# An expert's gate and up weights loaded in four transfers by halves of the contraction, with a semaphore for each half

## The chip, the cores and the metric

The kernel runs on one core of one Trainium2 chip. The metric is the device time of one execution in microseconds (us); lower is better. Below, PE is the matrix engine (TensorE), PEld its weight loads, DVE the vector engine, ACT the scalar engine, POOL the GpSimd engine and SP the sync engine, which here does little but issue transfers (DMAs).

## The reference, cut to what matters

The reference is one decoder block for 512 tokens of width 1024: two attention mixers and an output projection, then a mixture of experts, then a gated embedding and a final norm. The change touches the mixture of experts. After its norm every token picks 8 of 64 experts and has, for each,

```
h   = silu(x @ w_gate[e]) * (x @ w_up[e])      # w_gate, w_up: 1024 x 256, float32
out = (h @ w_down[e]) * weight_of_the_pair     # w_down: 256 x 1024, float32
```

An expert's three matrices are 1 MB each, so 64 experts are 192 MB that must come from HBM once.

## The kernel before, in words

The front and the middle of the kernel (attention, output projection, router, shared expert) run to about 545 us of the profiled execution. The expert stage follows, to about 1108 us, and then a tail of about 83 us that adds the experts' rows up, applies the embedding gate and writes the output.

The expert stage is 42 steps. Each step fills the 128 rows of a tile with gathered tokens of one, two or more experts: a full step has one expert of 128 rows, a pair two experts of 64, a trio is two steps that hold three experts, 96 rows of a first and 32 of a shared one, then 96 of a second and 32 of the shared one. `steps` lists, for each step, the experts with their rows; `first_step` and `last_step` say where an expert comes and goes. All counts are fixed when the program is built; only which expert stands at a place is looked up at run time.

In a step PE works in this order (`experts_tensor`): the wait for the transposed tokens and, for each expert that is new in the step, for its weights; `gate_up_products` (L1444): for k = 0 to 7 of the contraction one product for each row group of the step against `gate_up[slot][:, :, k, :]`; the transposes of the next step's tokens (L1434); token lists (L937); the previous step's down products (L1468); the transposes of the hidden values (L1451).

The weights live in 6 slots. A slot's gate and up tile is `raw[b]`, 128 partitions of 2 x 2048 float32; partition p holds rows 8p to 8p+7 of each matrix, which lie together in HBM, 8 KB for each partition. SP issues the loads (`experts_sync`) in the fixed order `loads`: for every expert it first waits until the step that last used the slot has done its gate and up products (semaphore `e_gu`), then `load_gate_up` (L980) issues one transfer for w_gate and one for w_up, both on the slot's semaphore `s_raw`; the down matrix is loaded by `load_down` (L984) when the slot's down products are done (`e_dn`). All weights go through one queue, in the order of their issue. POOL gathers the tokens of the step after next and scatters the finished rows with indirect transfers through a second queue; both queues share the core's 16 DMA engines.

Behind the last weights SP loads what the tail needs: the embedding rows (`prow`, L1500), which PE transposes in the last step (L1570), and the tail's matrices. Then `overflow_*` handles experts with more tokens than their rows, in a loop whose count is read at run time; it is empty in the profiled execution.

Of the kernel before, what the change touches and what calls it, by code (L numbers as in the profile page):

```python
# [108 lines left out]
def build(nc, a, dbg=None):  # L109
# [8 lines left out]
    with ctx:  # L118
# [1406 lines left out]
        def experts_tensor(pe):  # L1525
# [23 lines left out]
            for s in range(NS):  # L1549
                pe.wait_ge(E["x_in"], 2 * s + 2)  # L1550
                for r, _, _, _ in steps[s]:
                    if first_step[r] == s:
                        pe.wait_ge(s_raw[slot_of[r]], 2 * landed_at[r])
                now = lists_in.get(s, [s + LEAD] if s + LEAD < NS else [])
                for n in now[:-2]:
                    list_rows(n)
                gate_up_products(s)
                for n in now[-2:-1]:
                    list_rows(n)
                if s + 1 < NS:  # L1560
                    move_rows(s + 1)
                for n in now[-1:]:
                    list_rows(n)
                for v in shared_in.get(s, []):
                    shared_down(pe, *v)
                if s == NS - 1:
                    pe.wait_ge(s_prow, 16)
                    for c in range(2):
                        for t in range(NT):
                            last = nc.tensor.transpose(bank[BX[c]][:, t * P:(t + 1) * P], prow[:, t, c * P:(c + 1) * P], ident)  # L1570
                    last.then_inc(T["turned"], 1)
                if s:
                    down(s - 1)
                pe.wait_ge(E["hid"], s + 1)
                hidden_transposes(E)
# [75 lines left out]

        V = {n: sem("v_" + n) for n in "oh list idx xg xt_pe xt_dve gate_up gu silu hid hT_pe hT down dn o_act stored".split()}
        s_tick2, s_tick3, s_tick5 = sem("s_tick2"), sem("s_tick3"), sem("s_tick5")
# [18 lines left out]
        def overflow_gpsimd(pool):  # L1672
            pool.wait_ge(M["tables"], 2)
            more = pool.value_load(ntot[0:1, 0:1], min_val=0, max_val=NOV)
            with pool.If(more > 0):
                for b in range(2):
                    pool.wait_ge(stored[b], 16 * ((NS + 1 - b) // 2))
                with pool.Fori(0, more) as j:
                    pool.wait_ge(V["idx"], j + 1)
# [4 lines left out]
                    pool.wait_ge(V["o_act"], j + 1)  # L1684
                    pool.sem_inc(s_tick2, 1)
# [4 lines left out]
        def overflow_tensor(pe):  # L1690
            pe.wait_ge(M["tables"], 2)
            more = pe.value_load(ntot[0:1, 0:1], min_val=0, max_val=NOV)
            with pe.If(more > 0):
# [4 lines left out]
                with pe.Fori(0, more) as j:  # L1698
                    r = pe.value_load(etab[0:1, bass.ds(j, 1)], min_val=0, max_val=NE - 1)
                    pe.wait_ge(V["oh"], j + 1)  # L1700
                    for t in range(NT):
                        last = nc.tensor.matmul(bank[BL][:, 0:LIST], onehot[:, t, :], tokw[:, r, t, :], start=t == 0, stop=t == NT - 1)
                    last.then_inc(V["list"], 1)
# [3 lines left out]
                    pe.wait_ge(V["xt_dve"], j + 1)  # L1707
# [3 lines left out]
                    last.then_inc(V["gu"], 1)  # L1711
                    pe.wait_ge(V["hid"], j + 1)
                    hidden_transposes(V)
                    pe.wait_ge(V["hT"], j + 1)
                    pe.wait_ge(V["down"], 16 * j + 16)
                    down_products(Wd[last6[4]], V)
                    pe.wait_ge(V["o_act"], j + 1)

        def overflow_vector(dve):
            dve.wait_ge(M["tables"], 2)  # L1720
            more = dve.value_load(ntot[0:1, 0:1], min_val=0, max_val=NOV)
            with dve.If(more > 0):
# [3 lines left out]
                with dve.Fori(0, more) as j:  # L1726
# [3 lines left out]
                    nc.vector.tensor_tensor(onehot, slotq.unsqueeze(1).to_broadcast([P, NT, CAP]),  # L1730
                                            posm[:, r, :].unsqueeze(2).to_broadcast([P, NT, CAP]), ALU.is_equal).then_inc(V["oh"], 1)
                    dve.wait_ge(V["list"], j + 1)
                    dve.sem_inc(s_tick5, 1)
# [4 lines left out]
                    dve.drain()  # L1738
                    nc.vector.tensor_copy(idx_v, place1[:, 0:1]).then_inc(V["idx"], 1)
                    nc.vector.scalar_tensor_tensor(out=dst_v, in0=place1[:, 0:1], scalar=8.0, in1=listed1[:, 2:3], op0=ALU.mult, op1=ALU.add)  # L1740
                    nc.vector.tensor_tensor(w_v, place1[:, 1:2], listed1[:, 5:6], ALU.add)
                    dve.wait_ge(V["xt_pe"], 2 * j + 2)
                    for half in range(2):
                        last = nc.vector.tensor_copy(xgT[:, 4 * half:4 * half + 4, :], psv(BX[half], 4, P))
                    last.then_inc(V["xt_dve"], 1)
                    dve.wait_ge(V["silu"], j + 1)
                    nc.vector.tensor_tensor(hid, hid, bank[BH][:, EH:2 * EH], ALU.mult).then_inc(V["hid"], 1)
                    dve.wait_ge(V["hT_pe"], j + 1)
                    nc.vector.tensor_copy(hT, psv(BT2, 2, P)).then_inc(V["hT"], 1)
                    dve.wait_ge(V["dn"], j + 1)  # L1750
                    for half in range(2):
                        last = nc.vector.tensor_scalar(osb[0][:, 512 * half:512 * half + 512], bank[BO[half]][:, :], w_v, None, ALU.mult)
                    last.then_inc(V["o_act"], 1)
                    dve.wait_ge(V["stored"], 16 * j + 16)

        def overflow_scalar(act):
            act.wait_ge(M["tables"], 2)
            more = act.value_load(ntot[0:1, 0:1], min_val=0, max_val=NOV)
            with act.If(more > 0):
                act.wait_ge(E["hT_pe"], NS)  # L1760
                with act.Fori(0, more) as j:
                    act.wait_ge(V["gu"], j + 1)
                    nc.scalar.activation(hid, bank[BH][:, 0:EH], ACT.Silu).then_inc(V["silu"], 1)
                    act.wait_ge(V["hid"], j + 1)

# [255 lines left out]
```

## Time and profile before

| | us |
|---|---|
| median of 3 runs (1192.21 to 1193.77) | 1193.7 |
| the profiled execution | 1193.37 |
| its span in the trace, first instruction to last | 1191.6 |
| PE busy in the span | 1117.1 (94%) |
| DVE, ACT, POOL busy | 464.4, 280.7, 281.8 |
| DMA moved | 305.68 MB, mean 257 GB/s |
| issue to landing, median: w_gate, w_up, w_down | 18.8, 25.2, 29.3 |

Times in the rows are microseconds from the start of the span unless marked ns. "Share" of a DMA queue is the time that its packets took, over the time of all 16 DMA engines; it can exceed 100% by a little where records of packets overlap. A packet is one contiguous piece that one DMA engine moves. MB in the answers on DMA is a million bytes; KB and MB in the sizes of transfers are powers of two. The granted clock of PE is given as a share of its full speed.

### The profile page before, as it was taken

The page shows a single profiled execution, that of the slowest core. Times are in us where ns is not written, and L with a number is a line of the kernel's source. Part 1 is how long each engine was busy: PE and PEld are TensorE (multiplying, and loading weights), DVE is VectorE, ACT ScalarE, POOL GpSimd, SP SyncE. Part 2 cuts the span into 40 slices and gives each one's busy share as a digit, 9 for nine tenths or more (in the row PEclk, how much of TensorE's full clock was granted, in tenths as well). Part 3 has the DMA queues.
Part 4 walks back from the last instruction along what each step waited for, and adds up shares of the span by engine and source line. Part 5 has one row for each costly group of instructions (what it writes and reads, how often), then busy time and mean ns, then how long its engine had stood idle before and what let it go on. Part 6 is the DMA issues. An engine that isn't in the chain of part 4 may idle for free.

```text
span 1191.6 us, 19011 instructions
## 1 busy us (share of the span) xinstructions
PE 1117.1 (94%) x7562; PEld 651.0 (55%) x7563; DVE 464.4 (39%) x1041; ACT 280.7 (24%) x638; POOL 281.8 (24%) x213
## 2 busy tenths in 40 slices
PE   6999999999998989989999899999998989989796
PEld 5888787767766879554433334334343333433374
DVE  5145655554546633553224312212221111111786
ACT  5023333343336220010111111111111111111623
POOL 5522525333234420000111111211211111110032
PEclk9999999999998989979999999999999989999898
DMA  9911222221114313738999999999999999998761
GB/s 300 240 44 37 73 53 71 54 56 52 54 54 124 89 51 110 299 145 367 380 422 421 423 407 422 421 419 416 407 419 406 409 411 406 409 392 314 322 292 70
DMA packets 117785, 305.68 MB, mean 257 GB/s; under 512 B 21657, under 2 KB 79681, under 8 KB 91713
## 3 DMA queue, kind: packets, MB, share of 16 engines
q1 hardware_dynamic: 105568, 270.88, 59.4%
q0 software_dynamic: 12128, 33.57, 7.0%
q8 instruction: 61, 1.00, 0.3%
q14 instruction: 28, 0.22, 0.1%
HBM read 288.69 MB, written 26.21 MB: 264 GB/s over the span
## 4 chain that ended last, share of the span: by engine, by line
PE 74%; DMA 13%; issue 6%; SPq 3%; DVE 2%; POOLq 1%; ACT 1%; POOL 1%; DVEq 0%; ACTq 0%
PE bank L1444 19%; PE bank L457 16%; DMA sb_gate_up<-in_w_up 12%; PE bank L1468 8%; PE bank L1064 4%; PE bank L1052 4%; PE bank L466 3%; PE bank L490 3%; PE bank L521 3%; PE bank L1089 3%; PE bank L1434 2%; PE bank L503 2%; SPq L980 2%; PE bank L1033 1%; PE bank L541 1%
## 5 line engine op out<-in xcount | busy, mean ns | idle before, releaser
L1444 PE MATMUL bank<-sb_gate_up,sb_xgT 128*32 128x512 f32 (+2 forms) x2144 | 309.2, 616 | 20.9 <-DMA sb_gate_up<-in_w_up 20.9
L1444 PEld LDWEIGHTS bank<-sb_gate_up,sb_xgT 128*32 128x32 f32 (+2 forms) x2144 | 96.3, 120 | 201.8 <-issue 198.5
L457 PE MATMUL bank<-sb_x_hl,sb_w_hl 128*128 128x512 f32 x768 | 200.1, 404 | 1.3 <-DVE sb_x_hl L581 1.3
L457 PEld LDWEIGHTS bank<-sb_x_hl,sb_w_hl 128*128 128x128 f32 x768 | 137.3, 188 | 45.0 <-issue 15.6
L1468 PE MATMUL bank<-sb_down,sb_work 128*32 128x512 f32 (+2 forms) x1072 | 153.0, 595 | 1.4 <-ACT sb_work L1639 0.6
L1515 POOL DMA_INDIRECT expert_rows<-sb_rows_out,sb_work x42 | 43.3, 1030 | 460.1 <-DVE sb_rows_out L1587 460.1
L241 POOL TENSOR_TENSOR sb_w_hl<-sb_r,sb_w_hl 128x1024 fp32r<-128x1024 f32 x54 | 131.6, 2441 | 60.2 <-ACT sb_w_hl L1172 46.0
L1597 DVE TENSOR_TENSOR sb_work<-sb_work,bank 128x256 f32<-128x256 f32 x42 | 17.8, 423 | 281.3 <-ACT sb_work L1633 281.3
L1633 ACT ACTIVATE sb_work<-bank 128x256 f32<-128x256 f32 x42 | 16.2, 387 | 308.4 <-PE bank L1444 308.4
L1468 PEld LDWEIGHTS bank<-sb_down,sb_work 128*32 128x32 f32 (+2 forms) x1072 | 46.4, 116 | 76.3 <-issue 73.1
L235 POOL CAST sb_w_hl<-sb_r 128x1024 fp32r<-128x1024 f32 x35 | 37.7, 1076 | 202.7 <-PE bank L457 157.7
L769 ACT ACTIVATE sb_h<-sb_h,sb_small 128x128 f32<-128x128 f32 (+3 forms) x96 | 53.4, 558 | 132.6 <-DVE sb_small L659 132.6
L659 DVE CUSTOM_DVE_ANT_0 sb_h<-bank,sb_bias 128x128 f32<-128x128 f32 (+3 forms) x96 | 43.3, 489 | 103.7 <-PE bank L490 102.6
L1587 DVE TENSOR_SCALAR sb_rows_out<-bank,sb_work 128x512 f32<-128x512 f32 x42 | 31.5, 751 | 128.3 <-PE bank L1468 128.3
L1624 ACT ACTIVATE sb_rows_out<-bank,sb_work 128x512 f32<-128x512 f32 x42 | 28.9, 688 | 158.7 <-PE bank L1468 158.7
L973 POOL DMA_INDIRECT sb_xg<-xn_rows,sb_work x42 | 43.1, 1027 | 77.2 <-DVE sb_work L966 48.1
L1434 PEld LDWEIGHTS bank<-sb_cst,sb_xg 128*128 128x128 f32 x336 | 40.9, 193 | 30.8 <-issue 30.7
L1064 PE MATMUL bank<-sb_w_hl,sb_x_hl 128*128 128x256 f32 x384 | 48.5, 290 | 5.6 <-DVE sb_x_hl L1219 5.6
L1064 PEld LDWEIGHTS bank<-sb_w_hl,sb_x_hl 128*128 128x128 f32 x384 | 48.0, 199 | 6.0 <-issue 6.0
L779 ACT COPY sb_work<-bank 128x128 f32<-128x128 f32 (+4 forms) x104 | 40.4, 437 | 38.1 <-PE bank L503 33.0
L1434 PE MATMUL bank<-sb_cst,sb_xg 128*128 128x128 f32 x336 | 48.0, 286 | 0.0
L688 DVE TENSOR_SCALAR sb_h<-sb_h,sb_small 128x128 f32<-128x128 f32 (+3 forms) x96 | 44.4, 505 | 3.7
(253 smaller groups left out, 1263.1 us busy)
## 6 DMA issues: line engine op xcount, KB each, us to landing
sb_gate_up<-in_w_gate SPq DMA_DIRECT2D x64, 1024.0 KB, 18.8
sb_gate_up<-in_w_up SPq DMA_DIRECT2D x64, 1024.0 KB, 25.2
sb_down<-in_w_down SPq DMA_DIRECT2D x64, 1024.0 KB, 29.3
sb_r<-in_w_in SPq DMA_DIRECT2D x34, 512.0 KB, 3.8
sb_rows<-expert_rows SPq DMA_DIRECT2D x6, 2048.0 KB, 16.3
sb_r<-in_w_out SPq DMA_DIRECT2D x8, 512.0 KB, 3.9
sb_rows<-expert_rows SPq DMA_DIRECT2D x4, 1024.0 KB, 7.9
sb_h<-in_x SPq DMA_DIRECT2D x4, 512.0 KB, 5.1
```

Of the source, the lines that this page charges most:

```text
L241: nc.gpsimd.tensor_tensor(w6_hl[:, slot, 1], raw_at[buf], w6_hl[:, slot, 0].bitcast(F32), ALU.subtract).then_inc(s_split, 1)
L457: last = nc.tensor.matmul(out[:, :], w6_hl[:, slot_at[n], zw, k, :], x_hl[:, zx, k, :], start=k + i == 0, stop=k == KD - 1 and i == 2)
L659: nc.vector.tensor_tensor_reduce(out=sc[:, i % 3, hh, 0:n_of(u)], in0=bank[BS[hh]][:, 0:n_of(u)], in1=bias[:, u["pair"] % 2, hh, S - n_of( ...
L688: nc.vector.tensor_scalar(sc[:, i % 3, hh, 0:n_of(u)], sc[:, i % 3, hh, 0:n_of(u)], c[:, hh:hh + 1], None, ALU.mult).then_inc(F["scaled"], 1)
L769: nc.scalar.activation(sc[:, i % 3, hh, 0:n_of(u)], sc[:, i % 3, hh, 0:n_of(u)], ACT.Exp, scale=-1.0, bias=minus_max[:, i % 4, hh:hh + 1], ...
L973: nc.gpsimd.indirect_dma_start(out=xg[s % 2], out_offset=None, in_=xn2_d, in_offset=bass.IndirectOffsetOnAxis(ap=idx[:, s:s + 1], axis=0), ...
L1052: last = nc.tensor.matmul(bank[2 * (m % 4) + i][:, :], w6_hl[:, SLOT_OF[m], zw, k, :], x_hl[:, zx, k, :], start=k % 4 + j == 0, stop=k % 4 ...
L1064: last = nc.tensor.matmul(bank[t][:, (q % 2) * 256:(q % 2 + 1) * 256], x_hl[:, zx, k, t * P:(t + 1) * P], w6_hl[:, lo:lo + 2, zw, k, :], s ...
L1434: last = nc.tensor.transpose(bank[BX[half]][:, (k % 4) * P:(k % 4 + 1) * P], rows[:, k, :], ident)
L1444: last = nc.tensor.matmul(bank[BH][rows, :], xgT[:, k, rows], gate_up[slot_of[r]][:, :, k, :], start=k == 0, stop=k == KD - 1)
L1468: last = nc.tensor.matmul(bank[BO[i]][rows, :], hT[:, c, rows], Wd[slot_of[r]][:, c, i * 512:(i + 1) * 512], start=c == 0, stop=c == 1)
L1515: nc.gpsimd.indirect_dma_start(out=rows_d, out_offset=bass.IndirectOffsetOnAxis(ap=dst[:, s:s + 1], axis=0), in_=osb[s % 2], in_offset=Non ...
```

## The change

`load_gate_up` issues four transfers where it issued two. The first two bring columns 0 to 1023 of each partition's 2048 (the contraction's k = 0 to 3) of w_gate and of w_up, on the old semaphore `s_raw`; the other two bring columns 1024 to 2047 (k = 4 to 7) on a new semaphore `s_raw_too`. Each partition's piece is 4 KB instead of 8 KB. PE's wait moves from ahead of the step into `gate_up_products`: ahead of k = 0 for the first half, ahead of k = 4 for the second half. The number of matmuls and their order are the same.

```diff
-        s_raw = [sem(f"s_raw{b}") for b in range(NSLOT)]
+        s_raw, s_raw_too = [sem(f"s_raw{b}") for b in range(NSLOT)], [sem(f"s_raw_too{b}") for b in range(NSLOT)]
...
         def load_gate_up(sp, e, r):
 
-            for i, n in enumerate(("w_gate", "w_up")):
-                sp.dma_start(raw[slot_of[r]][:, i, :], a[n][0].rearrange("e (p k) n -> e p (k n)", k=KD)[e]).then_inc(s_raw[slot_of[r]], 16)
+            for half, landed_half in ((0, s_raw), (1, s_raw_too)):
+                cols = slice(1024 * half, 1024 * half + 1024)
+                for i, n in enumerate(("w_gate", "w_up")):
+                    sp.dma_start(raw[slot_of[r]][:, i, cols], a[n][0].rearrange("e (p k) n -> e p (k n)", k=KD)[e][:, cols]).then_inc(landed_half[slot_of[r]], 16)
...
             for k in range(KD):
+                if k % 4 == 0:
+                    for r, _, _, _ in steps[s]:
+                        if first_step[r] == s:
+                            nc.tensor.wait_ge((s_raw, s_raw_too)[k // 4][slot_of[r]], 2 * landed_at[r])
                 for r, row, n, _ in steps[s]:
...
             for s in range(NS):
                 pe.wait_ge(E["x_in"], 2 * s + 2)
-                for r, _, _, _ in steps[s]:
-                    if first_step[r] == s:
-                        pe.wait_ge(s_raw[slot_of[r]], 2 * landed_at[r])
```

The rest of the diff renumbers semaphores in the overflow loop: six semaphores are added for the halves, and most of the loop's own become two that are counted up, one for DVE and one for PE. The loop's transfers and its work stay as they were, with whole 8 KB pieces.

On SP, in the expert stage, this is what one late expert's loads look like before (the names ending in a number are the slots' tiles; 128x2048 is partitions x elements):

```order
L980 ISA [waits e_gu]
L980 DMA sb_gate_up_74<-in_w_gate 128x2048
L980 DMA sb_gate_up_74<-in_w_up 128x2048
L984 DMA sb_down_75<-in_w_down 128x2048 [waits e_dn]
L1482 TENSOR_LOAD sb_work
```

and the same place of the changed program:

```order
L982 ISA [waits e_gu]
L982 DMA sb_gate_up_74<-in_w_gate 128x1024
L982 DMA sb_gate_up_74<-in_w_up 128x1024
L982 ISA
L982 DMA sb_gate_up_74<-in_w_gate 128x1024
L982 DMA sb_gate_up_74<-in_w_up 128x1024
L986 DMA sb_down_75<-in_w_down 128x2048 [waits e_dn]
L1488 TENSOR_LOAD sb_work
```

Two transfers became four of half the size; nothing else changed its place. The waits are the same, and the down load stands behind four issues instead of two.

On PE, this is the start of step 40 of 0 to 41, the last one in which two new experts come (slots' tiles 70 and 74), before:

```order
L1451 MATMUL bank<-sb_cst,sb_work 128x128
L1444 MATMUL bank<-sb_gate_up_70,sb_xgT 32x512 [waits s_raw1,s_raw5,e_x_in]
L1444 MATMUL bank<-sb_gate_up_70,sb_xgT 32x512 x2
L1444 MATMUL bank<-sb_gate_up_74,sb_xgT 32x512
L1444 MATMUL bank<-sb_gate_up_70,sb_xgT 32x512 x3
L1444 MATMUL bank<-sb_gate_up_74,sb_xgT 32x512
```

and in the changed program the second half of the contraction starts with a wait of its own:

```order
L1450 MATMUL bank<-sb_gate_up_70,sb_xgT 32x512 [waits s_raw1,s_raw5,e_x_in]
L1450 MATMUL bank<-sb_gate_up_70,sb_xgT 32x512 x2
L1450 MATMUL bank<-sb_gate_up_74,sb_xgT 32x512
L1450 MATMUL bank<-sb_gate_up_70,sb_xgT 32x512 x3
L1450 MATMUL bank<-sb_gate_up_74,sb_xgT 32x512
L1450 MATMUL bank<-sb_gate_up_70,sb_xgT 32x512 [waits s_raw_too1,s_raw_too5]
L1450 MATMUL bank<-sb_gate_up_70,sb_xgT 32x512 x2
L1450 MATMUL bank<-sb_gate_up_74,sb_xgT 32x512
```

No matmul moved. The wait on `s_raw` now covers half of what it covered, and one wait on `s_raw_too` stands between the 16 products of k = 0 to 3 and the 16 of k = 4 to 7. Queued behind it on PE are the rest of the step's products and all that follows.

## Rows read from the trace of the kernel before

**Rows 1.** Chain of work that ended last, in order of time: start, us, what

```profile
1044.90 30.96 DMA sb_gate_up<-in_w_up
1075.86 0.14 issue
1075.99 8.77 PE bank L1444 x64
1085.85 3.57 PE bank L1468 x32
1089.86 7.00 PE bank L1444 x64
1096.86 1.02 PE bank L1570 x8
1102.53 3.69 PE bank L1468 x32
```

**Rows 2.** PE's waits, 545 to 1100 us: us in total, times, longest

```profile
PE bank L1444 <- DMA sb_gate_up<-in_w_up: 20.9, 8, 3.7
```

**Rows 3.** Engines by stretch; last: granted PE clock, DMA share, GB/s

```profile
560.00:566.00 6.00, 6.00 (x30) 1.83 (x26) 0.76 (x4) 0.00 (x0) 0.00 (x0) 1.00 0.37 151
566.00:681.00 115.00, 111.66 (x920) 42.52 (x918) 37.56 (x77) 17.34 (x36) 18.78 (x18) 1.00 1.00 411
681.00:1059.00 378.00, 361.49 (x2754) 141.38 (x2755) 72.89 (x170) 54.91 (x114) 57.13 (x57) 0.97 1.00 412
```

**Rows 4.** SP's waits, 545 to 680, then 870 to 960, then 960 to 1060

```profile
SPq L980 <- PE bank L1444: 79.7, 10, 17.3
SPq L984 <- PE bank L1468: 32.3, 9, 5.7
...
SPq L980 <- PE bank L1444: 0.6, 2, 0.3
...
SPq L984 <- PE bank L1468: 3.4, 2, 2.1
SPq L980 <- PE bank L1444: 3.0, 2, 2.3
```

**Rows 5.** SP's issues in time: start, us; then L980's transfers, 565 to 1050

```profile
566.33 0.34 SPq L980 DMA_DIRECT2D sb_gate_up<-in_w_gate  x1
...
1036.82 7.97 SPq L980 DMA_DIRECT2D sb_gate_up<-in_w_gate  x1
1044.90 2.06 SPq L980 DMA_DIRECT2D sb_gate_up<-in_w_up  x1
...
1052.94 3.19 SPq L980 DMA_DIRECT2D sb_gate_up<-in_w_up  x1
...
L980 SPq DMA_DIRECT2D sb_gate_up<-in_w_up x56: 340/436/8382, 566.8 to 1044.9; - x56
```

**Rows 6.** DMA packets, 490 to 500 us: all, then the SP queue

```profile
DMA packets 587, 4.25 MB, mean 425 GB/s; under 512 B 68, under 2 KB 68, under 8 KB 68
q1 hardware_dynamic: 587, 4.25, 100.8%
```

**Rows 7.** DMA packets, 590 to 1070 us: SP's queue, POOL's queue

```profile
q1 hardware_dynamic: 23173, 168.63, 85.0%
q0 software_dynamic: 10532, 29.24, 15.2%
```

**Rows 8.** PE in time about two late steps, 678 and 1072 on

```profile
681.55 9.79 PE L1444 MATMUL bank<-sb_gate_up,sb_xgT 128*32 128x512 f32 x64 [3.70 <-DMA sb_gate_up<-in_w_up]
...
1075.99 8.77 PE L1444 MATMUL bank<-sb_gate_up,sb_xgT 128*32 128x512 f32 x64 [1.80 <-DMA sb_gate_up<-in_w_up]
```

**Rows 9.** Last loads: issue, and KB with us to landing

```profile
1062.28 6.13 SPq L1500 DMA_DIRECT2D sb_ple_early<-in_p  x1
...
sb_gate_up<-in_w_up SPq DMA_DIRECT2D x1, 1024.0 KB, 31.6
...
sb_ple_early<-in_p SPq DMA_DIRECT2D x1, 512.0 KB, 31.0
```

More of the change, by code:

```diff
@@ L1650, in experts_scalar @@
                 round_gate(k)
-        V = {n: sem("v_" + n) for n in "oh list idx xg xt_pe xt_dve gate_up gu silu hid hT_pe hT down dn o_act stored".split()}
+        V = {n: sem("v_" + n) for n in "dve pe xg gate_up silu down stored".split()}
+        OH, IDX, XT_IN, HID, HT_IN, O_ACT = range(1, 7)
+        LISTED, XT_OUT, GU, HT_OUT, DN = 1, 3, 4, 5, 6
+        for n in ("xt_pe", "hT_pe", "dn"):
+            V[n] = V["pe"]
         s_tick2, s_tick3, s_tick5 = sem("s_tick2"), sem("s_tick3"), sem("s_tick5")
@@ L1678, in overflow_gpsimd @@
                 with pool.Fori(0, more) as j:
-                    pool.wait_ge(V["idx"], j + 1)
+                    pool.wait_ge(V["dve"], 6 * j + IDX)
                     pool.sem_inc(s_tick2, 1)
@@ L1699, in overflow_tensor @@
                     r = pe.value_load(etab[0:1, bass.ds(j, 1)], min_val=0, max_val=NE - 1)
-                    pe.wait_ge(V["oh"], j + 1)
+                    pe.wait_ge(V["dve"], 6 * j + OH)
                     for t in range(NT):
                         last = nc.tensor.matmul(bank[BL][:, 0:LIST], onehot[:, t, :], tokw[:, r, t, :], start=t == 0, stop=t == NT - 1)
-                    last.then_inc(V["list"], 1)
+                    last.then_inc(V["pe"], 1)
                     pe.wait_ge(V["xg"], 16 * j + 16)
@@ L1710, in overflow_tensor @@
                         last = nc.tensor.matmul(bank[BH][:, :], xgT[:, k, :], wgu[:, :, k, :], start=k == 0, stop=k == KD - 1)
-                    last.then_inc(V["gu"], 1)
-                    pe.wait_ge(V["hid"], j + 1)
+                    last.then_inc(V["pe"], 1)
+                    pe.wait_ge(V["dve"], 6 * j + HID)
                     hidden_transposes(V)
-                    pe.wait_ge(V["hT"], j + 1)
+                    pe.wait_ge(V["dve"], 6 * j + HT_IN)
                     pe.wait_ge(V["down"], 16 * j + 16)
                     down_products(Wd[last6[4]], V)
-                    pe.wait_ge(V["o_act"], j + 1)
+                    pe.wait_ge(V["dve"], 6 * j + O_ACT)
         def overflow_vector(dve):
@@ L1738, in overflow_vector @@
                     dve.drain()
-                    nc.vector.tensor_copy(idx_v, place1[:, 0:1]).then_inc(V["idx"], 1)
+                    nc.vector.tensor_copy(idx_v, place1[:, 0:1]).then_inc(V["dve"], 1)
                     nc.vector.scalar_tensor_tensor(out=dst_v, in0=place1[:, 0:1], scalar=8.0, in1=listed1[:, 2:3], op0=ALU.mult, op1=ALU.add)
                     nc.vector.tensor_tensor(w_v, place1[:, 1:2], listed1[:, 5:6], ALU.add)
-                    dve.wait_ge(V["xt_pe"], 2 * j + 2)
+                    dve.wait_ge(V["pe"], 6 * j + XT_OUT)
                     for half in range(2):
                         last = nc.vector.tensor_copy(xgT[:, 4 * half:4 * half + 4, :], psv(BX[half], 4, P))
-                    last.then_inc(V["xt_dve"], 1)
+                    last.then_inc(V["dve"], 1)
                     dve.wait_ge(V["silu"], j + 1)
[L1747 to L1750, printed above, removed]
+                    nc.vector.tensor_tensor(hid, hid, bank[BH][:, EH:2 * EH], ALU.mult).then_inc(V["dve"], 1)
+                    dve.wait_ge(V["pe"], 6 * j + HT_OUT)
+                    nc.vector.tensor_copy(hT, psv(BT2, 2, P)).then_inc(V["dve"], 1)
+                    dve.wait_ge(V["pe"], 6 * j + DN)
                     for half in range(2):
                         last = nc.vector.tensor_scalar(osb[0][:, 512 * half:512 * half + 512], bank[BO[half]][:, :], w_v, None, ALU.mult)
-                    last.then_inc(V["o_act"], 1)
+                    last.then_inc(V["dve"], 1)
                     dve.wait_ge(V["stored"], 16 * j + 16)
```

12 lines of the change are left out of this document (6 added, 6 removed).

## The prediction

> **What bounds the kernel now.** I read the chain of work first. Its expert stage is PE work broken by stretches of "DMA sb_gate_up<-in_w_up"; the last such stretch ends at 1075.86, and PE starts step 40's products at 1075.99 [rows 1]. From there to 1107 the chain is PE's own work without a stop: step 40, step 41 and the last down products. PE's waits say how often weights are late: 8 times, 20.9 us in all, 3.7 us at most [rows 2]. That looks like a PE-bound stage with small holes. The table by stretches corrects it: from 566 to 1059 us the DMA share is 1.00, with 411 and 412 GB/s [rows 3]. Both are nearly full, so the question is which sets the pace at the end. SP's waits answer it. From 545 to 680 us SP spends 79.7 + 32.3 us of 135 waiting until PE frees a slot; from 870 to 960 it waits 0.6 us, from 960 to 1060 6.4 us [rows 4]. In the late part single issues take up to 8.4 us instead of 0.34 [rows 5]: the queue takes no more, it is full. And the w_up on which step 40 waited was on its way for 30.96 us [rows 1]. So late in the stage the loads run back to back at the pace of the DMA engines, PE has caught up with them, and step 40's start is the time at which the DMA engines had worked off everything ahead of it. PE slack before it is only 1.80 us [rows 8].
>
> When did this unbroken run of loads start? At 560 to 566 the DMA share is 0.37 [rows 3], at 566.33 SP issues the next expert [rows 5], and from then on it is 1.00. From there to step 40's last weights are 56 experts (x56 in [rows 5]). Time added to each of these 56 loads moves step 40; time added before 566 falls into idle DMA time.
>
> **The price of smaller packets.** A half has 4 KB for each partition instead of 8, so the same bytes come in twice as many packets. What a packet costs beside its bytes can be worked out from two stretches with different packets. [Rows 6], nearly pure 8 KB loads: 587 packets, 4.25 MB, 100.8% of 16 x 10 us = 161.3 us of engine time. [Rows 7], POOL's queue with rows of 4 KB: 10,532 packets, 29.24 MB, 15.2% of 16 x 480 = 1167 us. Scaled to 29.24 MB (x 6.88), the first would be 4,039 packets and 1,110 us. So 6,493 more packets cost 57 to 58 us: **8.9 ns a packet**; what is left for bytes is (161.3 - 5.2) / 4.25 = 36.7 us a MB. A packet of 8 KB is then 309 ns, one of 4 KB 159 ns. The shares are rounded to 0.1%, which leaves 8.2 to 9.6 ns. SP's queue in the same 480 us took 85.0%, 6,528 us, where this formula gives 6,395: 2% more, which I take to stay as it is.
>
> An expert's gate and up are 256 packets of 8 KB now, 512 of 4 KB then. Each transfer also carries 16 small packets (68 under 512 B beside 519 of 8 KB [rows 6], one to eight), so two more transfers bring 32. That is 288 more packets for an expert, 18 for each of 16 engines, 18 x 8.9 = 160 ns. **Over 56 experts: +9.0 us** (8.3 to 9.7).
>
> The records overlap: 161.3 us of packets stand in 160 us of time [rows 6], 2.2 ns for each of 587. If all of that is a discount on the packet's own cost, 6.7 ns are left and the term is 6.8 us. That is my lower bound for a case in which packets cost at all.
>
> The Trainium skill (DMA: Bandwidth & Descriptors, "Why small descriptors are slow") gives a fixed overhead of about 3 cycles a packet beside 32 bytes of descriptor traffic; at its fabric clock of 850 MHz that is, as an estimate, 3.5 ns, and the term would be 18 x 56 x 3.5 = 3.5 us. The rows' 8.9 ns speak against so little.
>
> **The gain of starting on the first half.** The first half of w_gate and w_up is issued and served first; behind it come 16 packets of 4 KB on each engine, 16 x 159 = 2.5 us. SP's queue has 85% of the engines' time [rows 7], which makes it 3.0 us; without POOL's packets in between 2.5, with one of POOL's between every two 5.1. PE can start that much ahead of the last byte and does k = 0 to 3 meanwhile. A step's products take 7.00 us undisturbed [rows 1], half of them 3.5; so a lead of 3.0 is used up in full and the wait ahead of k = 4 is about nothing, and more than 3.5 could not be used. **-3.0 us** (2.5 to 3.5). It counts once, at step 40. At the seven late steps before it PE gets as much earlier, but it then only waits longer for the next late expert: the loads, at share 1.00, don't come sooner by it. The lead is not there for the down matrices either, which stay whole.
>
> The Trainium skill (Perfetto Trace Analysis, "DMA Optimizations") says that splitting transfers lets work start sooner if the DMA engines are generally idle, and that larger ones (2 to 4 or 8 KB) serve throughput. Here they are full, so by that page this change is on the wrong side.
>
> **What costs nothing, and under what cover.** SP issues 128 transfers more, 0.34 us each when the queue takes them [rows 5], 0.9 us for an expert. Early, SP has 112 us of 135 spare [rows 4] and the DMA engines work on loads issued before; late, SP stands before a full queue anyway. Without that cover it would be 0.9 us at each expert. On PE each step has at most two more waits in the middle of the products. Where the half has landed, I take them as free: the wait at the start of a step is already free when it is satisfied. If each broke the stream by 0.1 us, that would be 0.2 us in steps 40 and 41, the only ones whose PE time counts. Behind the second wait stand the silu on ACT, the next transposes and the down products; they are late only by what the half is late. The renumbered overflow loop runs zero times.
>
> **What is late next.** From step 40 on PE moves by 9.0 - 3.0 = 6.0 us, the loads behind it by 9.1. The last w_up, issued at 1052.94, landed 31.6 us later, 1084.5 [rows 5, 9]; its step starts at 1089.86. It keeps 2.2 of its 5.3 us of room. The embedding rows, issued at 1062.28, landed at 1093.3 and are needed at 1096.86 [rows 1, 9]: room 3.6 us, 0.5 us left. So nothing new waits, but more lead would be worth little: past 3.5 us the embedding rows would take over. After 1107 the tail hangs on the last scatter and moves as a whole.
>
> **Sum.** +9.0 - 3.0 = **+6.0 us** on 1193.37, 1199.4; on the median of 1193.7, which stands 0.3 higher, **1199.7 us**. With the bounds of the terms: +3.3 (6.8 - 3.5) to +7.2 (9.7 - 2.5), 1197.0 to 1200.9. One thing more moves it: after a wait PE's products sometimes run slower. The same 64 took 9.79 us after a wait of 3.70, 8.77 after 1.80 [rows 8], 7.00 without [rows 1]. Step 40 pays 1.8 us of this now and may pay 0 or 2.8 then. So the likeliest case reaches from 1195.2 to 1201.9.
>
> **Rivals.**
> 1. *A packet's own cost is hidden.* If an engine fetched the next packet wholly under the last, the term would be 0 and only the lead remained: -3.0 us, 1190.7, faster. It decides below 0.6 ns a packet, where 1,008 packets (18 x 56) cost 0.6 us and the sum is -2.4. For it speaks that the shares exceed 100%, so records overlap; against it that the overlap is 2.2 ns a packet where it needs 8.3. Chance 0.12.
> 2. *A packet costs between 0.6 and 5.4 ns*, so that price and lead cancel to within 2.4 us: at 3 ns 1193.7. The overlap would have to be 3.5 ns or more. Chance 0.13. The 3.5 ns worked out from the Trainium skill above would put the time here, at 1194.2.
> 3. *The queue's depth counts packets, not bytes.* SP now gets ahead until the queue is full, about 31 us of loads [rows 1]. If the limit is a number of packets or transfers, an expert's five transfers of mean 0.6 MB fill it where three of 1 MB did, and 31 us become 19. Then engines that have less to do than the slowest run dry sooner, and a wait of SP for PE can empty the queue. For it: the issues that last up to 8.4 us show a limit, and the late stretch has little spare. Against: late waits of SP are 2.3 us at most, well under 19, and the slowest engine, which sets the landing, keeps a full queue. If it emptied by 2 us at each of five late waits, +10 more: 1210. Chance 0.13.
> 4. *The split does nothing because k = 4 waits as long as the step did*: if both halves land together (the second half's packets slip in between on some engines), the lead is 0 and the sum +9.0, 1202.7. Chance 0.14.
>
> The likeliest case has 0.48.
>
> **How the numbers follow.** What a measurement can tell from no change is about 0.2%, 2.4 us. Slower: the likeliest case but for its lowest edge (0.46), rivals 3 and 4 (0.27), together 0.73. Same: rival 2 and that edge, 0.15. Faster: rival 1, 0.12. The range for 8 in 10 leaves out most of rival 1 and the far part of rival 3: 1191.5 to 1205.
>
> **What the profile of the changed kernel would show.** Packets 117,785 + 18,432 = about 136,200. The DMA share in 681 to 1059 us still 1.00, and the rate there down from 412 GB/s by 9 of 480 us, to about 404: this is the price. If it stays at 412, rival 1 or 2 holds. The last "DMA sb_gate_up" in the chain ends near 1082, and PE starts step 40 near 1082, with no or a tiny wait inside its products; a wait of 2 us or more there is rival 4. DMA share below 0.97 between 850 and 1050, or SP waits for PE over 10 us there, is rival 3. The tail behind the last down products lasts as long as before. I am wrong if SP's issues, PE's clock or the embedding rows show up with more than 2 us.

## The result and the profile after

The changed kernel takes 1202.9 us (median of 4 runs, 1200.5 to 1203.4); the kernel before, beside it on the same chip, 1193.0. The ratio is 1.0072 (95% interval 1.006 to 1.0084): 8.6 us slower (7.2 to 10.0). Below, a difference in us is the ratio less one, times the median of before; ratios go by the fast runs of a kernel, those within 1.5% of its fastest. The profiled execution took 1203.35 us with a span of 1201.5, 9.9 more than the span of before.

The line of the page on packets:

```profile
DMA packets 136218, 305.70 MB, mean 254 GB/s; under 512 B 23704, under 2 KB 81728, under 8 KB 126528
```

The table by stretches (columns as in [rows 3]):

```profile
566.00:681.00 115.00, 112.31 (x922) 42.56 (x918) 37.56 (x77) 17.30 (x36) 18.07 (x18) 1.00 1.00 400
681.00:1059.00 378.00, 354.68 (x2696) 138.81 (x2700) 71.89 (x168) 53.81 (x112) 57.60 (x57) 0.97 1.01 401
```

The DMA share is as it was, 1.00 and 1.01, PE's granted clock too, and the rate is 400 and 401 GB/s where it was 411 and 412 [rows 3]. The engines carry the same bytes and take longer. PE's waits on transfers between 545 and 1110 us (us in total, times, longest):

```profile
PE bank L1450 <- DMA sb_gate_up<-in_w_up: 17.1, 8, 4.1
PE bank L1474 <- DMA sb_down<-in_w_down: 9.4, 3, 4.4
PE bank L1573 <- DMA sb_ple_early<-in_p: 2.9, 1, 2.9
```

The wait for gate and up weights fell from 20.9 to 17.1 us [rows 2], but the down matrices and the embedding rows, for which PE had not waited, cost 12.3. PE in time, steps 40 and 41 (start, us, what; in brackets the wait ahead of it):

```profile
1082.99 7.07 PE L1450 MATMUL bank<-sb_gate_up,sb_xgT 128*32 128x512 f32 x64 [1.26 <-DMA sb_gate_up<-in_w_up]
1095.10 7.07 PE L1450 MATMUL bank<-sb_gate_up,sb_xgT 128*32 128x512 f32 x64
1105.10 1.09 PE L1573 MATMUL bank<-sb_cst,sb_ple_early 128*128 128x128 f32 x8 [2.93 <-DMA sb_ple_early<-in_p]
```

Step 40 starts 7.0 us later than in [rows 1]. All its 64 products run in 7.07 us without a break: the second half was there in time. They took 8.77 before [rows 8], so step 41 is only 5.2 us later. Then PE waits 2.93 us for the embedding rows, which makes 8.2 us. The chain of work shows why they are late (start, us, what; L1474 is the down products that freed a slot, L986 the issue that had waited for them):

```profile
1032.64 23.45 DMA sb_gate_up<-in_w_up
...
1065.96 3.45 PE bank L1474 x8
1069.41 1.35 SPq L986
...
1080.56 24.50 DMA sb_ple_early<-in_p
1105.06 0.04 issue
1105.10 1.09 PE bank L1573 x8
```

SP issued them at 1080.56, 18.3 us later than before, and they were under way 24.50 us, not 31.0 [rows 9]: they landed 11.8 us later. The w_up in the chain was under way 23.45 us where a late one took 30.96 [rows 1]. So the queue now holds fewer bytes, and SP stands before it sooner. One wait of SP for PE lies on this chain too: 4.0 us, until the down products were done at 1069.41. The rest of SP's waits for PE shrank. From 545 to 680 us, where there were 79.7 and 32.3 [rows 4]:

```profile
SPq L982 <- PE bank L1450: 65.9, 10, 11.5
SPq L986 <- PE bank L1474: 15.7, 7, 4.8
```

From 960 to 1060 us it does not wait for PE at all, and from 1060 to 1070 only those 4.0 us.

The tail begins with POOL's last scatter, and its first load of expert rows waits until that scatter has landed. Before and after:

```profile
1107.77 0.98 POOL L1515 DMA_INDIRECT expert_rows<-sb_rows_out,sb_work  x1 [3.73 <-DVE sb_rows_out L1587]
1111.68 1.99 SPq L1779 DMA_DIRECT2D sb_rows<-expert_rows  x4
...
1116.07 0.97 POOL L1521 DMA_INDIRECT expert_rows<-sb_rows_out,sb_work  x1 [3.73 <-DVE sb_rows_out L1590]
1121.33 1.98 SPq L1787 DMA_DIRECT2D sb_rows<-expert_rows  x4
```

The scatter starts 8.3 us later and the load 9.65 us later, nearly the whole 9.9; from the load to the end the tail takes 80.2 us, before 79.9. So 1.35 us come in between: from the scatter's start to that load pass 5.26 us, where it was 3.91.

Single profiles scatter. The changed program run again started step 40 at 1080.24 and not 1082.99, and waited only 0.5 us for the embedding rows. The kernel before started it at 1075.99, and `before_p_early` below, whose loads are the same up to there, at 1073.92. A difference of 2 or 3 us between two profiles is therefore no price; the experiments are read by their timed ratios first.

### The profile page after: what moved, and what is told of

Read it like the earlier page. It is cut to its first block, busy times and chain, and to the rows that moved or that the text cites. A ratio compares the mean times of both kernels' runs of the same rounds, so it can differ in the third digit from the quotient of the medians.

```text
span 1201.5 us, 19372 instructions
## 1 busy us (share of the span) xinstructions
PE 1117.0 (93%) x7562; PEld 651.3 (54%) x7563; DVE 464.2 (39%) x1041; ACT 280.2 (23%) x638; POOL 281.3 (23%) x213
## 2 busy tenths in 40 slices
DMA packets 136218, 305.70 MB, mean 254 GB/s; under 512 B 23704, under 2 KB 81728, under 8 KB 126528
## 4 chain that ended last, share of the span: by engine, by line
PE 63%; SPq 13%; DMA 13%; issue 6%; DVE 2%; POOLq 1%; ACT 1%; POOL 1%; DVEq 0%; ACTq 0%
PE bank L457 15%; PE bank L1450 12%; SPq L982 10%; PE bank L1474 7%; DMA sb_down<-in_w_down 5%; PE bank L1066 4%; DMA sb_gate_up<-in_w_up 4%; PE bank L1054 4%; PE bank L466 3%; PE bank L490 3%; PE bank L521 3%; PE bank L1091 3%; SPq L986 2%; PE bank L503 2%; DMA sb_ple_early<-in_p 2%
## 5 line engine op out<-in xcount | busy, mean ns | idle before, releaser
L1450 PE MATMUL bank<-sb_gate_up,sb_xgT 128*32 128x512 f32 (+2 forms) x2144 | 304.4, 607 | 17.1 <-DMA sb_gate_up<-in_w_up 17.1
L1474 PE MATMUL bank<-sb_down,sb_work 128*32 128x512 f32 (+2 forms) x1072 | 156.8, 611 | 10.8 <-DMA sb_down<-in_w_down 9.4
L1600 DVE TENSOR_TENSOR sb_work<-sb_work,bank 128x256 f32<-128x256 f32 x42 | 17.7, 422 | 272.7 <-ACT sb_work L1636 272.7
L1474 PEld LDWEIGHTS bank<-sb_down,sb_work 128*32 128x32 f32 (+2 forms) x1072 | 47.4, 119 | 88.6 <-issue 85.6
L973 POOL DMA_INDIRECT sb_xg<-xn_rows,sb_work x42 | 43.0, 1024 | 77.5 <-DVE sb_work L966 48.1
```

What stands on the lines that cost most here:

```text
L1474: last = nc.tensor.matmul(bank[BO[i]][rows, :], hT[:, c, rows], Wd[slot_of[r]][:, c, i * 512:(i + 1) * 512], start=c == 0, stop=c == 1)
```

## The experiments

Each was timed beside the kernel before on its own chip.

| kernel | transfers for an expert's gate and up, piece | PE waits by halves | ratio (95%) | us |
|---|---|---|---|---|
| changed kernel | 4, 4 KB | yes | 1.0072 (1.0060 to 1.0084) | +8.6 |
| the same again | 4, 4 KB | yes | 1.0100 (1.0084 to 1.0117) | +11.9 |
| both_waits | 4, 4 KB | no | 1.0083 (1.0070 to 1.0096) | +9.9 |
| after_p_early | 4, 4 KB | yes | 1.0067 (1.0053 to 1.0081) | +8.0 |
| near_halves | 4, 4 KB, adjacent | yes | 1.0042 (1.0028 to 1.0057) | +5.0 |
| near_halves_both | 4, 4 KB, adjacent | no | 1.0041 (1.0027 to 1.0054) | +4.9 |
| pieces_4k | 2, 4 KB | no | 1.0030 (1.0018 to 1.0042) | +3.6 |
| pieces_2k | 2, 2 KB | no | 1.0123 (1.0105 to 1.0141) | +14.7 |
| two_dummies | 2, 8 KB, and 2 of 64 bytes | no | 1.0051 (1.0035 to 1.0066) | +6.1 |
| by_partitions | 4, 8 KB, 64 partitions | no | 1.378 (1.372 to 1.385) | +451 |
| last_only | 2, 8 KB; one expert as changed | at step 40 | 1.0005 (0.9995 to 1.0014) | +0.6 |
| last_only_p_early | the same | at step 40 | 0.9995 (0.9986 to 1.0004) | -0.6 |
| before_p_early | 2, 8 KB | no | 1.0001 (0.9991 to 1.0010) | +0.1 |

### Is the start on the first half worth 3 us?

`both_waits` takes the lead away and keeps the transfers:

```diff
                 pe.wait_ge(E["x_in"], 2 * s + 2)
+                for r, _, _, _ in steps[s]:
+                    if first_step[r] == s:
+                        pe.wait_ge(s_raw[slot_of[r]], 2 * landed_at[r])
+                        pe.wait_ge(s_raw_too[slot_of[r]], 2 * landed_at[r])
```

> The changed kernel with both waits ahead of the step again, so the lead on the first half is gone and all else stays. If the lead is worth 3.0 us of the whole, as predicted, this is 3 us slower than the changed kernel: 1205.9 against 1193.0 before, +1.08%. Rival theory, from the trace after: step 41 waits 2.93 us for the embedding rows anyway, whose landing at 1105.06 hangs on the DMA queue alone, so step 40 may start 2.9 us later without moving the end: about 1203, no more than 1 us slower than the changed kernel. PE's wait on the embedding rows should then shrink to about nothing.

1203.9 us. The medians are 1 us apart and the intervals overlap by more than half. No 3 us show, though this pair alone does not exclude them. In PE's time, in a profiled run that took 1207.5 us, the step without its lead starts late, but PE finds the embedding rows there:

```profile
1090.18 8.77 PE L1446 MATMUL bank<-sb_gate_up,sb_xgT 128*32 128x512 f32 x64 [2.06 <-DMA sb_gate_up<-in_w_up]
...
1110.99 1.09 PE L1573 MATMUL bank<-sb_cst,sb_ple_early 128*128 128x128 f32 x8
```

`last_only` splits the one expert that step 40 waits for, in the kernel before:

```diff
+            if r == load_order[NE - 2]:
+                for half, landed_half in ((0, s_raw[slot_of[r]]), (1, s_raw_too)):
...
             for k in range(KD):
+                if k == 4 and s == first_step[load_order[NE - 2]]:
+                    nc.tensor.wait_ge(s_raw_too, 32)
```

> The kernel before, with the halves and the second wait for one expert alone, the one on whose weights step 40 waits last. 18 more packets for each engine: 0.2 us. Step 40 starts 2.5 to 3.0 us earlier, at 1073 to 1073.5 where it waited 1.80 us, but its tokens and down products free it at 1074.2 at the earliest: so 1.8 us earlier at most. Embedding rows land at 1093.5 and are needed at 1095: no new wait. 1191.2, -0.15%. If in addition the step's products run at 7.00 instead of 8.77 us because the wait is gone, 1189.5. Rival: the wait only moves into the products, and nothing is gained: 1193.

1194.4 us beside 1193.7: nothing gained. Yet the wait is gone. Step 40 starts at 1073.64 without one, where the kernel before waited 1.80 us [rows 8] and `before_p_early` 2.04. The chain leaves PE after 53 of the step's 64 products and runs on over the tail's matrices, which stand behind all weights:

```profile
1073.71 6.08 PE bank L1453 x53
1079.79 18.88 DMA sb_w_gate_ple<-in_w_ple_gate
```

More than half of the time that PE was ahead is lost at the tail's beginning:

```profile
1103.88 0.98 POOL L1524 DMA_INDIRECT expert_rows<-sb_rows_out,sb_work  x1 [3.89 <-DVE sb_rows_out L1596]
1109.88 1.91 SPq L1788 DMA_DIRECT2D sb_rows<-expert_rows  x4
```

The last scatter starts 3.9 us earlier than in the profile before, the load that waits for it only 1.8: 6.00 us pass between them, before 3.91. SP's queue was still on the engines then, with 42 packets from 1103 to 1105 us, where there were 8 from 1107 to 1109 before. That the scatter is slow because it shares the engines with these last loads fits, but was not tested.

### What do the packets cost alone?

`pieces_4k` keeps two transfers and one wait, but lays gate and up alternately in the slot by halves, so that each partition's 8 KB of a transfer arrive as two pieces of 4 KB; `pieces_2k` does it in quarters (h=4).

```diff
+        raw_by = [v.rearrange("p a b -> p (a b)").rearrange("p (h i m) -> p h i m", h=2, i=2) for v in raw]
...
-                sp.dma_start(raw[slot_of[r]][:, i, :], a[n][0].rearrange("e (p k) n -> e p (k n)", k=KD)[e]).then_inc(s_raw[slot_of[r]], 16)
+                sp.dma_start(raw_by[slot_of[r]][:, :, i, :], a[n][0].rearrange("e (p k) n -> e p (k n)", k=KD)[e].rearrange("p (h m) -> p h m", h=2)).then_inc(s_raw[slot_of[r]], 16)
```

> Two transfers of 1 MB as before, PE waits as before, but gate and up are interleaved by halves in the slot, so every partition's 8 KB arrive in two pieces of 4 KB. Packet theory: 16 more packets for each engine and expert, 16 x 8.9 ns x 57 = 8.1 us and no lead: 1201.2, +0.68%, with the late DMA rate at 401 to 404 GB/s instead of 412. Theory that the number of transfers costs: 1193 to 1195. If the queue's depth counts packets, the last w_up is under way for about 20 us instead of 31, and the embedding rows are issued 8 us and more later than the loads' own delay explains.

> Two transfers of 1 MB, but each partition's 8 KB in four pieces of 2 KB. 48 packets more for each engine and expert than before, where pieces of 4 KB had 16 more and cost 5.8 us at step 40 and 4.1 us in the median. A constant cost for each packet: three times that, +12 to +17 us, 1206 to 1211, step 40 near 1093. If a second visit or the edge of a piece costs more than packets do, it would not be proportional. If the queue's depth counts packets (16 of 4 KB made 31 us 23), the last w_up is under way for 13 to 15 us, and SP's waits for PE begin to empty the queue: then more than 17.

They took 1197.8 and 1207.6 us. By stretches, the 4 KB pieces first, then the 2 KB pieces:

```profile
681.00:1059.00 378.00, 355.88 (x2708) 139.24 (x2712) 71.92 (x168) 53.80 (x112) 57.51 (x57) 0.96 1.01 404
```

```profile
681.00:1059.00 378.00, 353.17 (x2680) 139.38 (x2680) 71.88 (x168) 53.91 (x112) 56.96 (x57) 0.97 1.02 392
```

Pieces of 4 KB are 16 packets more on each engine for an expert, 896 over 56 experts: 3.6 us, 4.0 ns a packet (2.4 to 5.6). Pieces of 2 KB are 48 more, 2,688: 14.7 us, 5.5 ns (4.7 to 6.3). That is what reaches the end of the kernel, and it is about half of the forecast's 8.9 ns. The engines themselves pay more. All packets from 681 to 1059 us, before, then with 4 KB and with 2 KB pieces:

```profile
DMA packets 26590, 155.59 MB, mean 412 GB/s; under 512 B 4869, under 2 KB 4869, under 8 KB 10374
DMA packets 36650, 152.64 MB, mean 404 GB/s; under 512 B 4810, under 2 KB 4810, under 8 KB 31270
DMA packets 56144, 148.33 MB, mean 392 GB/s; under 512 B 4670, under 2 KB 4670, under 8 KB 50966
```

The engines are full in all three. 16 x 378 us over the MB gives 38.9, 39.6 and 40.8 us of engine time a MB, for 171, 240 and 379 packets a MB: 10.9 ns for each further packet with 4 KB, 9.2 with 2 KB. From 566 us on, with 202.9, 199.3 and 194.8 MB moved by 1059, it is 9.9 and 7.7. So at the engines the forecast's price is about right, each figure from one profile.

By 1059 us the stream with 4 KB pieces is 8.8 us behind that of before, the one with 2 KB pieces 20.5 us. Step 40 starts 5.8 and 14.0 us later in the profiles, the first of them the slowest of six runs, and the timed cost is 3.6 and 14.7 us. A part is taken up behind 1059: before, the DMA share is 0.72 from 1070 to 1076 us and 0.82 from 1076 to 1090, some 4 us of idle engine time, while with 4 KB pieces it is 1.02 and 0.96 and with 2 KB pieces 1.03 and 1.04. So a slower stream seems to fill time in which the engines of the kernel before were not full; this is read from the shares, and no run tests it.

A late w_up of `pieces_4k` was under way 22.84 us, of `pieces_2k` 16.45. The queue holds fewer bytes with two transfers as well, so it is not the number of transfers alone that fills it; smaller packets fill it sooner.

### Where does the rest come from: more transfers, or the way the halves lie in HBM?

`two_dummies` is the kernel before with a transfer of 64 bytes behind each of w_gate and w_up, to its own tile and semaphore:

```diff
+                c = 2 * load_order.index(r) + i
+                sp.dma_start(nothing[0:16, c:c + 1], a["g_final"][0:16].rearrange("(p c) -> p c", c=1)).then_inc(s_nothing, 16)
```

> The kernel before, whole pieces of 8 KB, with two transfers of 64 bytes more for each expert (one behind w_gate, one behind w_up, to a place nobody reads, nobody waits for them). 4 small packets more for each engine and expert: 4 x 8.9 ns x 57 = 2.0 us at most, 1.5 at the 6.4 ns that the pieces of 4 KB cost. Theory A, a transfer has a cost of its own on the DMA engines or in the queue (both_waits against pieces_4k: 8 us at step 40 for 112 transfers more): 7 to 10 us, 1201 to 1204. Theory B, what cost there was the order in which a partition's 8 KB are fetched, in two visits that lie a transfer apart: 1195 to 1196.

1198.7 us, +6.1 (4.2 to 7.9), between the two expectations. It moves four more packets on each engine for an expert, 224 over 56 experts, which is 27 ns each: a tiny packet, or the one that closes a transfer, costs far more than the cut of a large piece. Which of the two it is stays open; `near_halves` below also has two transfers more for each expert, beside `pieces_4k`, and costs only 1.4 us more, which points at the tiny packets.

`near_halves` splits the contraction as rows 0 to 511 and 512 to 1023. A half's pieces then lie next to each other in HBM, 512 KB in a row, where those of the changed kernel are 4 KB of every 8. Transfers, bytes, packets and waits are those of the changed kernel (the page counts 136,218 packets for both).

```diff
-a[n][0].rearrange("e (p k) n -> e p (k n)", k=KD)[e][:, cols]
+a[n][0].rearrange("e (h p k) n -> e h p (k n)", h=2, k=4)[e][half]
...
-            rows = src.rearrange("q (p k) -> q k p", k=KD)
+            rows = src.rearrange("q (h p k) -> q h k p", h=2, k=4)
```

> The changed kernel with another split of the contraction: the first half is rows 0 to 511 and each partition takes rows 4p to 4p+3 of it, so a transfer reads 512 KB of HBM in one run instead of every second 4 KB of a megabyte; the tokens' transposes follow that order. Transfers, packets, semaphores and waits are those of the changed kernel. Theory A (each transfer costs): no better than the changed kernel, 1202 to 1204. Theory B (the order of fetching costs): 4 to 8 us better, 1195 to 1199, and the late DMA rate back from 401 to 404 GB/s or more.

> The changed kernel once more, beside the next three on one chip. +9 to +11 us on the kernel before, so that the gap of some 6 us to the kernel with two transfers in pieces of 4 KB (+4.1) is confirmed or not. Step 40's products start at 1081 to 1085.

`near_halves` took 1198.1, the changed kernel in the same comparison 1204.7 (1.0100). Against 1.0072 and 1.0100, 1.0042 is 3.6 to 6.9 us less. This much is shown: where the halves lie costs at least as much as the packets do. Why it costs is not shown, and the rates of the profiles hardly show it: 402 GB/s late beside 401 in both profiles of the changed kernel, and early 411 beside 400 in one of them and 409 in the other. The stretches of `near_halves`:

```profile
566.00:681.00 115.00, 112.13 (x908) 42.56 (x911) 36.77 (x75) 16.73 (x35) 19.14 (x18) 1.00 1.02 411
681.00:1059.00 378.00, 355.91 (x2740) 140.82 (x2730) 71.89 (x168) 53.92 (x112) 56.75 (x56) 0.98 1.01 402
```

`by_partitions` was to bring the number of transfers without more packets of data: four transfers of 64 partitions with 8 KB each.

```diff
+            for part_of in (slice(0, 64), slice(64, 128)):
+                for i, n in enumerate(("w_gate", "w_up")):
+                    sp.dma_start(raw[slot_of[r]][part_of, i, :], a[n][0].rearrange("e (p k) n -> e p (k n)", k=KD)[e][part_of, :]).then_inc(s_raw[slot_of[r]], 16)
```

> Four transfers for an expert's gate and up, but by halves of the partitions: pieces stay 8 KB, PE waits for all four at the start of the step. Packet theory: only 32 small packets more for an expert, 2 for each engine, 2 x 8.9 ns x 57 = 1.0 us: 1194, +0.1%. Theory that the number of transfers costs (each fills a place of the queue, SP is held up, the loads behind the last weights are issued later): most of the +9.8 us stays, 1198 to 1203, and the embedding rows are issued well after 1062.

1666.5 us is the median of six runs from 1635.5 to 1676.3. The stretch from 681 to 1059 us:

```profile
681.00:1059.00 378.00, 226.08 (x1675) 84.38 (x1672) 53.61 (x117) 30.74 (x64) 32.71 (x32) 0.79 1.02 227
```

and in it the packets, MB and share of SP's and of POOL's queue:

```profile
q1 hardware_dynamic: 10747, 72.85, 87.2%
q0 software_dynamic: 4435, 12.60, 14.7%
```

The engines are as busy, share 1.02, and move 227 GB/s. A megabyte takes SP's queue 0.872 x 16 x 378 / 72.85 = 72 us of engine time, where 0.850 x 16 x 480 / 168.63 = 39 were enough [rows 7]. POOL's gathers and scatters, which are the same, go from 40 to 71. It says nothing on the number of transfers, but much on how not to split. The Trainium skill (SBUF — State Buffer, "Can I just issue two DMAs to hit both halves?") says that two transfers to the two partition halves do not add up; the trace agrees, with 227 beside 412 GB/s.

### Is the wait for the embedding rows the reason that the lead is lost?

`near_halves_both` takes the lead from `near_halves` (the same edit as in `both_waits`); `after_p_early` is the changed kernel with the embedding rows loaded ahead of the last three down matrices; `before_p_early` and `last_only_p_early` have that same move.

```diff
                     load_gate_up(sp, expert[x], r)
+                    if x == NE - 1:
+                        sp.wait_ge(E["gu"], x_of[NE - 6] + 1)
+                        sp.dma_start(prow, a["p"][0, 0].rearrange("(t p) n -> p t n", p=P)).then_inc(s_prow, 16)
```

> The near halves (contraction split as rows 0 to 511 and 512 to 1023, so that a partition's pieces of one transfer lie 4 KB apart, four transfers, two semaphores), but PE waits for both halves ahead of the step, as in both_waits. It measures what starting on the first half is worth where the order of fetch costs nothing. If the lead is worth its forecast 3.0 us at the end of the kernel, the time is that of near_halves plus 3: about 1201. If the lead is given back behind step 40, as both_waits beside the changed kernel suggested, it is within 1 us of near_halves: 1197.5 to 1199.

> The changed kernel, but the embedding rows are loaded ahead of the last three down matrices instead of behind them; all other transfers and waits are the same. Theory A, the queue holds fewer bytes and the embedding rows come too late, which is a cost of its own behind step 40: the wait of up to 2.9 us in step 41 is gone and the time is 1200 to 1201.5. Theory B, the loads as a whole are late and it only matters which is last: the last down matrices wait instead, and the time is that of the changed kernel, 1202.5 to 1204.5.

> The kernel before with two edits: halves in four transfers for the one expert that step 40 waits for (as in last_only), and the embedding rows ahead of the last three down matrices. In last_only PE started step 40 without a wait and nothing was gained at the end. If the embedding rows held it up behind step 40, this gives back the lead: 1190.5 to 1192. If the last down matrices or the rows that POOL and the tail need hold it up, it stays at 1193 to 1195.

> The kernel before with only the embedding rows moved ahead of the last three down matrices, the control of the two others. PE waits for neither now, so no change is expected from the theory that only the last late piece counts: 1193 to 1194.5. If the last down matrices then come too late, up to 1.5 us slower.

With or without the lead the near halves cost the same, +5.0 and +4.9 us. The two profiles show the exchange. PE's waits on transfers, 545 to 1110 us, with the lead:

```profile
PE bank L1450 <- DMA sb_gate_up<-in_w_up: 14.1, 7, 3.2
PE bank L1474 <- DMA sb_down<-in_w_down: 13.1, 5, 4.0
PE bank L1573 <- DMA sb_ple_early<-in_p: 2.5, 1, 2.5
```

Steps 40 and 41 in time, with the lead:

```profile
1078.68 7.07 PE L1450 MATMUL bank<-sb_gate_up,sb_xgT 128*32 128x512 f32 x64 [2.72 <-DMA sb_gate_up<-in_w_up]
...
1100.43 1.14 PE L1573 MATMUL bank<-sb_cst,sb_ple_early 128*128 128x128 f32 x8 [2.50 <-DMA sb_ple_early<-in_p]
```

and without it, again the waits and then steps 40 and 41 in time:

```profile
PE bank L1446 <- DMA sb_gate_up<-in_w_up: 24.2, 8, 4.5
PE bank L1470 <- DMA sb_down<-in_w_down: 0.5, 1, 0.5
```

```profile
1080.90 7.07 PE L1446 MATMUL bank<-sb_gate_up,sb_xgT 128*32 128x512 f32 x64 [1.43 <-DMA sb_gate_up<-in_w_up]
...
1100.08 1.10 PE L1573 MATMUL bank<-sb_cst,sb_ple_early 128*128 128x128 f32 x8
```

Step 40 starts 2.2 us earlier with the lead, no more than single profiles differ, and at L1573 PE stands where it stands without it. The sums over the stage show the exchange better. What PE gains at the gate and up weights, 10.1 us, it pays at the down matrices and embedding rows, 15.1. The changed kernel in its two profiles waits 17.1 and 13.5 us for gate and up and 12.3 and 13.1 for the others; `both_waits` 31.4 and nothing.

At the end the two meet again. The last scatter starts at 1113.05 with the lead and 1111.05 without, the load that waits for it at 1116.77 and 1116.57: the earlier scatter again takes the longer.

`after_p_early` took 1204.1 us, no better than the changed kernel: it had no wait for the embedding rows, but 12.9 us for down matrices, and its chain, too, ran over the tail's matrices,

```profile
1094.89 18.98 DMA sb_w_gate_ple<-in_w_ple_gate
1113.97 1.16 ACT sb_w_gate_hi L1632
```

so nothing shows the 2.93 us wait to be a cost of its own; it was the place where the late load stream showed. `before_p_early`, 1194.5 us, is no different from before; with the halves at one expert as well it is 1194.1, and the interval holds 1. No version was shown to be faster than the kernel before.

## Why the prediction was right in sign and too low

It forecast 1199.7 us; 1202.9 is inside its range of 1191.5 to 1205, and above the likeliest case's own, 1195.2 to 1201.9. Each step:

- **What bounds the kernel.** Right up to 1059 us, where its rows end. The stage runs at the pace of the DMA engines; share 1.01 and 401 GB/s after, with 1.00 and about 404 forecast. Packets: 136,218, with about 136,200 forecast. Behind 1059 the kernel before had idle engine time, see the next step.
- **"Time added to each of these 56 loads moves step 40."** Only in part. `pieces_4k` had its stream 8.8 us behind by 1059 us and cost 3.6 (2.2 to 5.0) at the end, `pieces_2k` 20.5 and 14.7 (12.5 to 16.8). In the sum the doubled pieces are 3.6 us, not 8.
- **"8.9 ns a packet".** Held at the engines, where cut pieces of the same queue pay 8 to 11 ns; the end of the kernel sees 4.0 (2.4 to 5.6) at 4 KB and 5.5 (4.7 to 6.3) at 2 KB. That it fits is partly luck: it compared two queues and two kinds of transfer, and POOL's 10,532 packets are not all rows of 4 KB, as 29.24 MB make 2.8 KB on average.
- **Missing in the sum: how a half lies in HBM.** 3.6 to 6.9 us. The forecast took two transfers more for their packets alone, and a half's piece for any piece. `near_halves` beside `pieces_4k` leaves 1.4 us for the two extra transfers, less than these intervals can tell from nothing. Packets counted in full stood in for this missing term, so that +9.0 for the load stream came out close to the 8.0 to 11.9 of the four kernels with the changed kernel's transfers. That agreement is a coincidence of two errors.
- **"The gain of starting on the first half. -3.0 us."** PE does start sooner on its weights: over the stage it waits 14.1 us for gate and up where it waits 24.2 without the lead. At the end nothing of it is left: +5.0 with it and +4.9 without on the near halves, and +0.6 (-0.6 to 1.7) where it was the only change. This is the step that made the forecast too low.
- **"So nothing new waits."** This is why. The forecast left the embedding rows 0.5 us of room, by moving them with the load stream. They landed 11.8 us later, not 9.1, since SP was held longer before a queue that holds fewer bytes and once, 4.0 us, by PE. And everything behind the split weights is late with the stream and has no lead: down matrices, embedding rows, the tail's matrices. Even the last scatter, which the forecast let move "as a whole" with the tail, took longer where it came earlier. The rule "it counts once, at step 40" would have needed all of these to have spare time.
- **Rival 3, the queue's depth.** Its premise holds, in part: a late w_up is under way 23 us instead of 31, where the rival had 19. Its consequence doesn't: the DMA share stays at 1.01, and SP's waits for PE shrink, but for the one of 4.0 us at 1065.
- **Rival 4, 1202.7 us.** Its number was hit, and at the end the lead is worth nothing, as it says. Its mechanism is not what the profiles show: PE waited 13.5 to 17.7 us for gate and up in four profiles with the lead and 24.2 and 31.4 in the two without, so the first halves were there earlier.
- **Step 40's products.** The forecast left open that they might run without the 1.8 us that they lose in [rows 8]. In the profiled run they did, which hid as much of the delay until the embedding rows took it back. Of the other runs of these transfers one had 7.07 and two 8.66 and 8.77 us; it is scatter, not effect.

The Trainium skill (DMA: Bandwidth & Descriptors, "Why small descriptors are slow") has a fixed overhead of about 3 cycles a packet, from which the prediction worked out an estimate of 3.5 ns and set its rows against it. The engines' 8 to 11 ns do not agree with it; the 4.0 ns that reach the end at 4 KB lie near it only because a part of the loss was taken up. The Trainium skill (Perfetto Trace Analysis, "DMA Optimizations") ties the gain of splitting to idle DMA engines; at a share of 1.01 the runs agree, with nothing gained by the lead and 8.6 us lost.

## What to carry to other kernels

Where the transfers run back to back, an earlier start on part of the data only moves the wait to the next thing in the same queue: look at everything that stands behind, to the last load and the last scatter, before a lead is put into a sum. A price a packet at full engines is not yet a price at the end: look at the engines' share up to the end of the stage for idle time that a slower stream can fill. If a load has to be split, cut it so that each part is contiguous in HBM and spans all partitions: here that was worth 3.6 to 6.9 us of 8.6 to 11.9.

## What the runs showed of the hardware that was not expected

- A stage with its gate and up weights in transfers to 64 partitions, pieces of 8 KB, moved 227 GB/s at a DMA share of 1.02, where with 128 partitions it moved 412. The gathers and scatters of the other queue slowed by nearly the same factor, 40 to 71 us of engine time a megabyte.
- Halves that take 4 KB out of every 8 KB of HBM cost 3.6 to 6.9 us more over the stage than the same pieces adjacent.
- In full engines a further packet cost 8 to 11 ns of engine time, 9.9 and 10.9 with pieces of 4 KB, 7.7 and 9.2 with 2 KB.
- The time that a late w_up spends in the full queue fell from 31 to 23 us when the pieces went from 8 to 4 KB, with four transfers and with two, and to 16.5 with 2 KB: the queue's limit is not a number of bytes.
- From the start of the last scatter to the load that waits for it passed 3.7 to 3.9 us in four profiles and 5.3 to 6.2 in nine, `by_partitions` left aside. In both comparisons above, the scatter that started 2 or 4 us earlier took the longer, so half or more of what PE had gained was gone.
- Two transfers of 64 bytes for each expert cost 6.1 us (4.2 to 7.9) in a stage whose DMA engines are full.
